# Causal masks written into the score banks by ScalarE instead of a TensorE matmul, with the order of work dealt anew

## The chip, the cores and the metric

One core of a Trainium2 chip. The metric is the device time of one execution in microseconds; the median of several is given. Engines are named as in the profile: PE (TensorE), DVE (VectorE), ACT (ScalarE), POOL (GpSimd) and SP (SyncE, which here only starts transfers).

## What is computed

A trunk of two layers on x with 256 tokens of width 1024: first native sparse attention with 16 heads in 4 groups, then an HGRN2 recurrence. In the core of the attention, for each block of 128 queries and each branch:

```python
ss = jnp.einsum('bqgrd,bqgmd->bqgrm', qb, k_sel).astype(jnp.float32) * scale
p_s = masked_softmax(ss, m_s)          # keys later than the query get -1e30
o_s = jnp.einsum('bqgrm,bqgmd->bqgrd', p_s.astype(v_sel.dtype), v_sel)
...
o = gb[..., 0:1] * o_c + gb[..., 1:2] * o_s + gb[..., 2:3] * o_w
...
x <- x + W_out( mixer(RMSNorm(x)) * silu(z) )
```

Here o_c comes from compressed blocks of 32 tokens, o_s from selected blocks of 64 (with 256 tokens all of them are selected), o_w from a sliding window. The second layer has the same frame with a gated linear recurrence as its mixer, and a norm ends the trunk.

## The kernel before

Weights stream in as f32. Each slice `raw` is split into two parts that TensorE multiplies at full speed: ACT copies it to `w_hi` (L871), DVE subtracts to `w_lo` (L1114). Each product of activations and weights is then three matmuls (hi by hi, hi by lo, lo by hi). These are most of PE's work; nearly all matmuls are issued by the helper `mm` at L587.

What PE does in which order is one list, `SCHEDULE`, made by `schedule()` from two strings, `ORDER` for the attention layer and `H_ORDER` for the second: each letter takes the next step of its kind. ACT, DVE and POOL walk the same list and do, at a step's place, what belongs to it: ACT and DVE never run ahead of an instruction of their own that waits. Some work is moved off its step's place by numbers: `SPREAD` and `LAG` say how many steps behind the previous use of the weight buffer `w_hi` and `w_lo` are made, `Z_LAG`, `PROD_LAG` and `CMP_LAG` move pieces of DVE's work, `HEAD` orders the splits of the first unit and `FIRST_LOADS` its transfers.

Kinds of step that matter here: `pa` and `pb` are pieces of projections (12 matmuls or 6); `stage` transposes rotated keys and queries (L689); `s` makes one score item; `pt` transposes its probabilities (L766) into bank 7 or 1 in turn; `pv` multiplies them with values; `sc` makes the scores against compressed keys, in two halves, `scT` and `pcT` go with them; `lev` is a level of the recurrence.

There are 24 score items (`ITEMS`, L63): 8 for the first block of queries (4 heads by 128 keys) and 16 for the second (2 heads by 256 keys). Each fills one PSUM bank of 128x512, banks 2 to 5 in turn (`S_BANKS`). A step `s` waits on PE until the bank's previous user is done (the semaphores `drained`), issues four k by q matmuls, and then adds the mask as a fifth: the identity `ident_b` by `tri_b`, a bf16 triangle of large negative numbers, into all 512 columns (first block, columns 0 to 511) or into the second half of each head's keys (256 columns):

```python
if i == 0:
    m = mm(ps[:], ident_b[:], bc(tri_b[:], 4, 1), False, True)
else:
    m = mm(ps[:].rearrange("p (r k q) -> p r k q", r=2, k=2)[:, :, 1], ident_b[:], bc(tri_b[:], 2, 1), False, True)
```

Then DVE finds the negated row maxima (`nmax`, L1362), ACT takes exponentials with row sums (L980), DVE the factors (`scl`, L1142 and L1145), POOL multiplies them in (`prob`, L500), PE transposes, and ACT or DVE copies the result out (L969 or L1374). Where a `pv` group ends DVE applies the gate (L1384), ACT and DVE split the result (L887, L1122).

Of the kernel before, what the change touches and what calls it, by code (L numbers as in the profile page):

```python
# [72 lines left out]
Z_LAG = 3  # L73
# [139 lines left out]
HEAD = [('h', 0, 0), ('h', 0, 1), ('w', 0), ('w', 1), ('h', 1, 0), ('h', 1, 1), ('w', 2), ('h', 0, 2), ('h', 0, 3), ('h', 1, 2), ('h', 1, 3), ('w', 3), ('w', 4), ('h', 0, 4), ('h', 0, 5), ('w', 5), ('h', 1, 4), ('h', 1, 5), ('w', 6), ('h', 0, 6), ('h', 0, 7), ('w', 7), ('h', 1, 6), ('h', 1, 7)]  # L213
FIRST_LOADS = [('x', 0, 0), ('x', 1, 0), ('w', 0), ('w', 1), ('w', 2), ('x', 0, 1), ('w', 3), ('x', 1, 1), ('w', 4), ('w', 7), ('w', 6), ('w', 5)]
# [8 lines left out]
SPREAD = {U_KW: (1, 0, 5, 2), U_Q0: (5, 0, 27, 21), U_Q1: (0, 67, 23, 54), U_Z0: (0, 0, 4, 0), U_Z1: (2, 8, 0, 7), U_O0: (19, 11, 5, 37), U_O1: (41, 79, 76, 147), V_V0: (1, 5, 1, 3), V_V1: (0, 0, 17, 40), V_F0: (0, 0, 36, 14), V_Q0: (17, 0, 43, 82), V_F1: (0, 4, 0, 2), V_Q1: (0, 3, 36, 13), V_Z0: (2, 0, 2, 3), V_Z1: (3, 0, 5, 53), V_O0: (3, 6, 0, 18), V_O1: (4, 2, 8, 7)}  # L223
GATED_LAG = 6
CMP_LAG = 3
GATED_AT = [max(LAST[("pv", job)], LAST[Z_GROUPS[-1]] + job) for job in range(4)]
LAG = {U_O0: 2, U_O1: 6, V_Z0: 0, U_Z0: 2, U_Q1: 7, V_O1: 0, V_Q0: 1, V_F1: 0, V_Z1: 7, V_F0: 9, V_V1: 1, U_Z1: 4, U_KW: 0, U_Q0: 0, V_V0: 0, V_O0: 4, V_Q1: 8}
SPLIT_HI_AT, SPLIT_LO_AT = split_places()


def program(nc, t_in, out):
    with ExitStack() as ctx:
# [352 lines left out]
        def _(pe):  # L585
# [18 lines left out]
            for n, (step, banks) in enumerate(SCHEDULE):  # L604
# [12 lines left out]
                if first and k > 0:  # L617

                    pe.wait_ge(drained[b], k)
# [64 lines left out]
                elif kind == "stage":  # L684
# [175 lines left out]
        def _(act):  # L860
# [33 lines left out]
            for n, (step, _) in enumerate(SCHEDULE):  # L894
                kind, key = step[0], bank_key(step)
                if LAST.get(key) == n:
                    ps = bk(key)
                    if step == ("hT", 0, 0, 0):
# [726 lines left out]
```

## Time and profile before

| | |
|---|---|
| median of 3 runs | 317.01 us (316.68 to 317.07) |
| the profiled execution | 316.97 us, span 314.8 us |
| mean granted TensorE clock | 0.995 |
| busy share of the span | PE 98%, DVE 76%, ACT 59%, POOL 15% |

The span runs from the first to the last instruction, 2.2 us less than the execution's own time. Busy shares say how full an engine is over the whole program; the slices say where; the chain that ended last says which engine's work set the end. Matmuls overlap in the records: the length of one is not what it costs PE, the distance between two starts in a row is.

### The profile page before, as it was taken

To read this page: it belongs to the slowest core of one execution; us is meant where nothing else is said; L and a number is where in the kernel's file an instruction comes from. 1 tells how busy PE (TensorE), PEld (TensorE's weight loads), DVE (VectorE), ACT (ScalarE), POOL (GpSimd) and SP (SyncE) were. 2 spreads that over 40 slices of the span, in tenths; PEclk is the share of its full clock that TensorE was granted. 3 is DMA by queue.
4 is the path that set the end of the run, shared out by engine and by line. 5 is a ranking of instruction groups with operands and counts; after the bars stand their busy time and mean duration, and the time that the engine had idled before them with its cause. 6 is when DMAs were issued, how large, how long until landed. Compare 5 with 4: busy or idle time off the path is not lost.

```text
span 314.8 us, 5857 instructions
## 1 busy us (share of the span) xinstructions
PE 307.0 (98%) x2228; PEld 261.5 (83%) x2228; DVE 239.4 (76%) x423; ACT 184.5 (59%) x391; POOL 46.3 (15%) x51
## 2 busy tenths in 40 slices
PE   8999999999999999999999999999999899999993
PEld 6799788878799897787688889999997678798882
DVE  2978993989889969998848825387598997488941
ACT  3883561477693776857446834757374106998432
POOL 1003001131311352456000100000000100132000
PEclk9999999999999999999999999999999999999997
DMA  7999999064802900070170984364573425001011
GB/s 219 397 369 359 294 367 368 7 262 104 165 2 70 200 1 2 0 269 0 67 271 0 346 309 130 144 220 149 174 260 114 155 79 193 1 3 67 2 67 67
DMA packets 27820, 49.34 MB, mean 157 GB/s; under 512 B 2377, under 2 KB 6737, under 8 KB 27793
## 3 DMA queue, kind: packets, MB, share of 16 engines
q1 hardware_dynamic: 24896, 44.32, 42.9%
q10 hardware_dynamic: 2384, 2.63, 2.6%
q0 software_dynamic: 512, 2.03, 1.7%
q8 instruction: 18, 0.29, 0.4%
q14 instruction: 10, 0.07, 0.1%
HBM read 47.92 MB, written 1.05 MB: 156 GB/s over the span
## 4 chain that ended last, share of the span: by engine, by line
PE 90%; DVE 7%; issue 2%; ACT 0%; DVEq 0%
PE bank L587 83%; PE bank L766 4%; DVE qk L1173 1%; DVE w_lo L1114 1%; PE bank L631 1%; PE bank L689 1%; DVE y_hg L1442 1%; PE bank L841 1%; DVE y_hg L1436 0%; DVE q L1289 0%; DVE prod L1184 0%; DVE qk L1186 0%; DVE y_hg L1430 0%; PE bank L744 0%; PE bank L739 0%
## 5 line engine op out<-in xcount | busy, mean ns | idle before, releaser
L1114 DVE TENSOR_TENSOR w_lo<-raw,w_hi 128x1024 fp32r<-128x1024 f32 (+1 forms) x80 | 87.3, 1143 | 21.8 <-ACT w_hi L871 21.6
L871 ACT ACTIVATE w_hi<-raw 128x1024 fp32r<-128x1024 f32 (+1 forms) x80 | 72.6, 966 | 15.7 <-PE bank L587 11.6
L587 PE MATMUL bank<-w_hi,h_hi 128*128 128x512 f32 x192 | 78.1, 407 | 0.8 <-DVE w_lo L1114 0.8
L587 PE MATMUL bank<-w_hi,h_lo 128*128 128x512 f32 x192 | 75.1, 391 | 0.0
L587 PE MATMUL bank<-w_lo,h_hi 128*128 128x512 f32 x192 | 75.1, 391 | 0.0
L587 PE MATMUL bank<-h_hi,w_hi 128*128 128x256 f32 x224 | 64.3, 287 | 0.0
L587 PE MATMUL bank<-h_lo,w_hi 128*128 128x256 f32 x224 | 63.4, 283 | 0.0
L587 PE MATMUL bank<-h_hi,w_lo 128*128 128x256 f32 x224 | 63.4, 283 | 0.0
L587 PEld LDWEIGHTS bank<-h_hi,w_hi 128*128 128x128 f32 x224 | 42.9, 192 | 1.1 <-issue 0.8
L587 PEld LDWEIGHTS bank<-w_hi,h_hi 128*128 128x128 f32 x192 | 36.1, 188 | 9.0 <-issue 2.1
L587 PEld LDWEIGHTS bank<-h_lo,w_hi 128*128 128x128 f32 x224 | 42.9, 192 | 0.3
L587 PEld LDWEIGHTS bank<-h_hi,w_lo 128*128 128x128 f32 x224 | 42.9, 192 | 0.0
L587 PEld LDWEIGHTS bank<-w_hi,h_lo 128*128 128x128 f32 x192 | 36.0, 188 | 7.8
L587 PEld LDWEIGHTS bank<-w_lo,h_hi 128*128 128x128 f32 x192 | 36.1, 188 | 6.8 <-DVE w_lo L1233 0.3
L980 ACT ACTIVATE prob<-bank,nmax 128x128 f32<-128x128 f32 (+1 forms) x64 | 26.2, 422 | 19.7 <-DVE nmax L1362 18.2
L500 POOL TENSOR_TENSOR prob<-prob,scl 128x512 f32<-128x512 f32 x24 | 25.9, 1079 | 38.5 <-DVE scl L1145 19.6
L1173 DVE TENSOR_TENSOR qk<-qk,ft 128x1024 f32<-128x1024 f32 x12 | 14.6, 1232 | 4.5 <-PE bank L587 4.5
L1362 DVE TENSOR_REDUCE nmax<-bank 128x2 f32<-128x512 f32 (+1 forms) x24 | 16.4, 681 | 0.2 <-PE bank L587 0.2
L587 PE MATMUL bank<-k,q 128*128 128x256 f32 x96 | 16.3, 301 | 0.0
L587 PEld LDWEIGHTS bank<-qk 128*64 128x64 f32 (+2 forms) x368 | 12.1, 136 | 3.2 <-issue 3.2
L766 PE MATMUL bank<-ident,prob 128*128 128x128 f32 x96 | 14.1, 275 | 0.0
L587 PEld LDWEIGHTS bank<-k,q 128*128 128x128 f32 x96 | 13.3, 191 | 0.9 <-issue 0.8
(207 smaller groups left out, 401.2 us busy)
## 6 DMA issues: line engine op xcount, KB each, us to landing
raw<-in_hg SPq DMA_DIRECT2D x16, 1024.0 KB, 7.0
raw<-in_nsa SPq DMA_DIRECT2D x10, 1024.0 KB, 8.2
raw<-in_nsa_out SPq DMA_DIRECT2D x8, 512.0 KB, 8.2
raw<-in_hg_out SPq DMA_DIRECT2D x4, 1024.0 KB, 6.2
raw<-in_nsa SPq DMA_DIRECT2D x2, 1120.0 KB, 7.2
raw<-in_nsa SPq DMA_DIRECT2D x8, 256.0 KB, 6.0
w<-in_w1k SPq DMA_DIRECT2D x2, 1024.0 KB, 12.8
w<-in_w1v ACTq DMA_DIRECT2D x2, 1024.0 KB, 7.1
```

The lines of the kernel that those rows point to most:

```text
L500: nc.gpsimd.tensor_tensor(v(pb_), v(pb_), bc(scl[:, it, 0:nb], 512 // nb, 2), ALU.mult).then_inc(scaled, 1)
L587: return nc.tensor.matmul(o, lhsT, rhs, start=start, stop=stop, skip_group_check=True)
L631: m = nc.tensor.transpose(ps[:, j * P:(j + 1) * P], src[:, c:c + P], ident[:])
L689: m = nc.tensor.transpose(ps[:, c * P:(c + 1) * P], rp[:, 2 + j % 2, c * P:(c + 1) * P], ident[:])
L766: m = nc.tensor.transpose(ps[:, c * P:(c + 1) * P], probs[:, prob_slot(it), c * P:(c + 1) * P], ident[:])
L841: m = nc.tensor.transpose(ps[:, j * P:(j + 1) * P], y_hg[:, c, col:col + P], ident[:])
L871: m = nc.scalar.activation(dst, src, ACT.Copy)
L980: m = nc.scalar.activation(probs[:, prob_slot(it), c * w:(c + 1) * w], ps[:, c * w:(c + 1) * w], ACT.Exp, bias=nmax[:, it, c:c + 1], accum ...
L1114: m = V.tensor_tensor(lo, src, hi.bitcast(F32), ALU.subtract)
L1173: V.tensor_tensor(both, both, factor, ALU.mult).then_inc(qk_up, 1)
L1362: V.tensor_reduce(nmax[:, it, 0:nb], ps[:].rearrange("p (a b) -> p a b", a=nb), AX.X, ALU.max, negate=True).then_inc(rowmax, 1)
L1442: V.copy_predicated(cut(dst), cut(bc(l_mask[:, lv - 1], 4, 1)), src).then_inc(taken(key), 1)
```

## The change

- The 24 mask matmuls and the bf16 identity are gone. A tile `mask_b` holds a zero half (set by POOL) and the triangle. ACT copies it into the score bank (`put_mask`) ahead of the k by q matmuls, which all accumulate onto it: the whole 512 columns, as four triangles for the first block, as zero and triangle for each of two heads for the second.
- `put_mask` waits on ACT for the drain of the bank's last use. PE's step `s` waits for `masked` in place of `drained`. The copies stand at `MASK_AT`, from the order of steps: right behind the last step of the bank's previous use, and never out of the items' own order. With four banks, the mask of item n+4 stands right behind the exponentials of item n. The masks of items 0, 1 and 2 stand in the projections ahead of the scores, those of 3 to 6 together behind the last `stage`.
- The four transposes of a `stage` step are issued as one accumulation group; they are the same four instructions.
- `ORDER`, `H_ORDER`, `HT_ORDER`, `HEAD`, `FIRST_LOADS`, `SPREAD`, `LAG`, `Z_LAG`, `PROD_LAG` and `CMP_LAG` have new values. `ACT_TURNS` (which transposed items ACT copies out), the gates' places and the scaling of probabilities are as before.

The diff, with the tables cut to a few of their lines:

```diff
-Z_LAG = 3
+Z_LAG = 4
...
-PROD_LAG = (5, 0)
+PROD_LAG = (4, 2)
...
-FIRST_LOADS = [('x', 0, 0), ('x', 1, 0), ('w', 0), ('w', 1), ('w', 2), ('x', 0, 1), ('w', 3), ('x', 1, 1), ('w', 4), ('w', 7), ('w', 6), ('w', 5)]
+FIRST_LOADS = [('x', 0, 0), ('w', 0), ('x', 1, 0), ('w', 1), ('w', 2), ('x', 0, 1), ('x', 1, 1), ('w', 4), ('w', 3), ('w', 7), ('w', 5), ('w', 6)]
...
-CMP_LAG = 3
+CMP_LAG = 2
...
+MASK_LAG = 0
+def mask_places():
+    places, at = {}, 0
+    for it in range(NI):
+        b, k = USES[("s", it)]
+        before = next(LAST[key] for key, use in USES.items() if use == (b, k - 1))
+        at = max(at, min(LAST[("s", it)] - 1, before + MASK_LAG))
+        assert at < LAST[("s", it)]
+        places.setdefault(at, []).append(it)
+    return places
+MASK_AT = mask_places()
...
-        ident_b = sb("ident_b", [P, P], BF16)
-        tri_b = sb("tri_b", [P, P], BF16)
+        mask_b = sb("mask_b", [P, 2, P], BF16)
...
-                if first and k > 0:
+                if kind == "s":
+                    pe.wait_ge(masked, step[1] + 1)
+                elif first and k > 0:
                     pe.wait_ge(drained[b], k)
...
-                        m = nc.tensor.transpose(ps[:, c * P:(c + 1) * P], rp[:, 2 + j % 2, c * P:(c + 1) * P], ident[:])
+                        m = nc.tensor.matmul(ps[:, c * P:(c + 1) * P], rp[:, 2 + j % 2, c * P:(c + 1) * P], ident[:], start=c == 0,
+                                             stop=c == 3, is_transpose=True, skip_group_check=True)
...
-                            mm(ps[:, r2 * S:(r2 + 1) * S], q2[:, h, i * P:(i + 1) * P], keys, r2 == 0 and part == 0, False)
-                    if i == 0:
-                        m = mm(ps[:], ident_b[:], bc(tri_b[:], 4, 1), False, True)
-                    else:
-                        m = mm(ps[:].rearrange("p (r k q) -> p r k q", r=2, k=2)[:, :, 1], ident_b[:], bc(tri_b[:], 2, 1), False, True)
+                            m = mm(ps[:, r2 * S:(r2 + 1) * S], q2[:, h, i * P:(i + 1) * P], keys, False, r2 == 1 and part == 1)
...
+            def put_mask(it):
+                b, k = USES[("s", it)]
+                act.wait_ge(drained[b], k)
+                if it == 0:
+                    act.wait_ge(mask_set, 2)
+                if ITEMS[it][0] == 0:
+                    dst, src = bank[b][:].rearrange("p (a q) -> p a q", a=4), bc(mask_b[:, 1], 4, 1)
+                else:
+                    dst, src = bank[b][:].rearrange("p (r k) -> p r k", r=2), bc(mask_b[:].rearrange("p k q -> p (k q)"), 2, 1)
+                nc.scalar.activation(dst, src, ACT.Copy).then_inc(masked, 1)
...
-                        nc.scalar.activation(ident_b[:], ident[:], ACT.Copy).then_inc(idents, 1)
...
-                        nc.scalar.activation(tri_b[:], tri, ACT.Copy).then_inc(idents, 1)
+                        nc.scalar.activation(mask_b[:, 1], tri, ACT.Copy).then_inc(mask_set, 1)
...
+                for it in MASK_AT.get(n, []):
+                    put_mask(it)
...
+            GP.memset(mask_b[:, 0], 0.0).then_inc(mask_set, 1)
```

What the tables do to the order, at three places. Lines are those of each kernel's own code: 18 to 27 higher in the changed one.

ACT from the third score item's exponentials on (`prob`), with the first half of the compressed scores (`s_c<-bank`), the queries of the last `stage` (`q`), weight splits (`w_hi`) and the tanh of the gate path (`bank<-zT`), before:

```order
L980 ACTIVATE prob,rsum<-bank,nmax 128x128 x4
L954 ACTIVATE s_c<-bank 128x512
L957 ACTIVATE lb<-lb 128x16
L927 ACTIVATE q<-bank 64x4x128 x2
L871 ACTIVATE w_hi<-raw 128x512 x6
L986 ACTIVATE bank<-zT 128x512
L980 ACTIVATE prob,rsum<-bank,nmax 128x128 x8
L961 ACTIVATE s_c<-s_c 128x16x16
L980 ACTIVATE prob,rsum<-bank,nmax 128x128 x4
L986 ACTIVATE bank<-zT 128x512
```

and now:

```order
L1005 ACTIVATE prob,rsum<-bank,nmax 128x128 x8
L979 ACTIVATE s_c<-bank 128x512
L982 ACTIVATE lb<-lb 128x16
L952 ACTIVATE q<-bank 64x4x128 x2
L905 ACTIVATE bank<-mask_b 128x512 x4
L1011 ACTIVATE bank<-zT 128x512
L885 ACTIVATE w_hi<-raw 128x512 x6
L1005 ACTIVATE prob,rsum<-bank,nmax 128x128 x4
L905 ACTIVATE bank<-mask_b 128x512
L1005 ACTIVATE prob,rsum<-bank,nmax 128x128 x4
L905 ACTIVATE bank<-mask_b 128x512
L986 ACTIVATE s_c<-s_c 128x16x16
```

The masks of items 3 to 6 and the tanh stand ahead of the six splits, and a mask behind each set of exponentials.

PE around the second half of the compressed scores (`q,kc_t`), with score items (`k,q`), transposes of probabilities (`ident,prob`), values (`prob_t,v_tok` and `p_ct`) and pieces of the z projection (`h_hi,w_hi` and the like), before:

```order
L587 MATMUL bank<-h_hi,w_lo 128x256
L587 MATMUL bank<-prob_t,v_tok 64x256 x2
L587 MATMUL bank<-q,kc_t 32x512 x4
L587 MATMUL bank<-k,q 128x256 x4
L587 MATMUL bank<-tri_b,ident_b 128x2x128
L766 MATMUL bank<-ident,prob 128x128 x4
L587 MATMUL bank<-h_hi,w_hi 128x256
L587 MATMUL bank<-h_lo,w_hi 128x256
L587 MATMUL bank<-h_hi,w_lo 128x256
L587 MATMUL bank<-h_hi,w_hi 128x256
```

and now:

```order
L780 MATMUL bank<-ident,prob 128x128 x8
L605 MATMUL bank<-k,q 128x256 x4
L605 MATMUL bank<-prob_t,v_tok 64x256 x4
L605 MATMUL bank<-p_ct,vc_hi 128x512
L605 MATMUL bank<-p_ct,vc_lo 128x512
L605 MATMUL bank<-q,kc_t 32x512 x4
L605 MATMUL bank<-k,q 128x256 x4
L605 MATMUL bank<-prob_t,v_tok 64x256 x2
L780 MATMUL bank<-ident,prob 128x128 x8
L605 MATMUL bank<-prob_t,v_tok 64x256 x2
```

The step stands later, behind the second group's last values, and transposes and the third group's values follow two steps behind it, where a mask and pieces of z followed. The first half of these scores moved too: of the z pieces around it two (24 matmuls) now stand ahead of it, none before.

DVE in the levels of the recurrence, with the decayed factors (`qk<-qk,ft`), the levels' results (`y_hg`) and weight splits (`w_lo`), before:

```order
L1442 COPY_PREDICATED y_hg<-l_mask,bank 128x64x2 x2
L1173 TENSOR_TENSOR qk<-qk,ft 128x2x256x2
L1442 COPY_PREDICATED y_hg<-l_mask,bank 128x64x2
L1114 TENSOR_TENSOR w_lo<-raw,w_hi 128x1024 x2
L1442 COPY_PREDICATED y_hg<-l_mask,bank 128x64x2
L1173 TENSOR_TENSOR qk<-qk,ft 128x2x256x2
L1114 TENSOR_TENSOR w_lo<-raw,w_hi 128x1024 x2
L1442 COPY_PREDICATED y_hg<-l_mask,bank 128x32x4 x2
L1173 TENSOR_TENSOR qk<-qk,ft 128x2x128x4
L1442 COPY_PREDICATED y_hg<-l_mask,bank 128x32x4 x2
L1173 TENSOR_TENSOR qk<-qk,ft 128x2x128x4
```

and now:

```order
L1141 TENSOR_TENSOR w_lo<-raw,w_hi 128x1024
L1469 COPY_PREDICATED y_hg<-l_mask,bank 128x64x2 x2
L1200 TENSOR_TENSOR qk<-qk,ft 128x2x256x2
L1469 COPY_PREDICATED y_hg<-l_mask,bank 128x64x2 x2
L1200 TENSOR_TENSOR qk<-qk,ft 128x2x256x2
L1141 TENSOR_TENSOR w_lo<-raw,w_hi 128x1024 x3
L1469 COPY_PREDICATED y_hg<-l_mask,bank 128x32x4 x2
L1200 TENSOR_TENSOR qk<-qk,ft 128x2x128x4
L1469 COPY_PREDICATED y_hg<-l_mask,bank 128x32x4 x2
L1200 TENSOR_TENSOR qk<-qk,ft 128x2x128x4
```

Four splits stood in two pairs; now one stands ahead of the second level and three together behind the two factors that follow.

## Rows read from the trace of the kernel before

**Rows 1.** the page's first part: busy time, share, instructions of each engine
```profile
span 314.8 us, 5857 instructions
PE 307.0 (98%) x2228; PEld 261.5 (83%) x2228; DVE 239.4 (76%) x423; ACT 184.5 (59%) x391; POOL 46.3 (15%) x51
```

**Rows 2.** the page's second part: tenths of busy time and clock by slice
```profile
PE   8999999999999999999999999999999899999993
PEclk9999999999999999999999999999999999999997
```

**Rows 3.** the page's fourth part: chain that ended last, by engine, by line
```profile
PE 90%; DVE 7%; issue 2%; ACT 0%; DVEq 0%
PE bank L587 83%; PE bank L766 4%; DVE qk L1173 1%; DVE w_lo L1114 1%; PE bank L631 1%; PE bank L689 1%; DVE y_hg L1442 1%; PE bank L841 1%; DVE y_hg L1436 0%; DVE q L1289 0%; DVE prod L1184 0%; DVE qk L1186 0%; DVE y_hg L1430 0%; PE bank L744 0%; PE bank L739 0%
```

**Rows 4.** busy time of each engine by stretch; columns in the first row
```profile
core 0: us, PE busy (x) PEld busy (x) DVE busy (x) ACT busy (x) POOL busy (x), PEclk, DMA share, GB/s
80.00:152.00 72.00, 71.80 (x561) 60.70 (x559) 62.77 (x139) 49.51 (x167) 27.82 (x26) 1.00 0.32 80
...
25.00:77.00 52.00, 52.00 (x318) 42.91 (x317) 44.63 (x81) 26.14 (x39) 9.34 (x7) 1.00 0.74 250
```

**Rows 5.** PE's instructions grouped by line and shape: count, busy us, mean ns, idle before
```profile
L587 PE MATMUL bank<-tri_b,ident_b 128*128 128x256 bf16 x16 | 4.5, 283 | 0.0
L587 PE MATMUL bank<-tri_b,ident_b 128*128 128x512 bf16 x8 | 3.1, 390 | 0.0
```

**Rows 6.** PE in order of time around 99 us: start, length, engine, line, operation
```profile
99.04 0.63 PE L587 MATMUL bank<-k,q 128*128 128x256 f32 x4
99.51 0.39 PE L587 MATMUL bank<-tri_b,ident_b 128*128 128x512 bf16 x1
...
99.86 0.28 PE L587 MATMUL bank<-h_lo,w_hi 128*128 128x256 f32 x1
99.97 0.28 PE L587 MATMUL bank<-h_hi,w_lo 128*128 128x256 f32 x1
```

**Rows 7.** ACT's instructions grouped by line and shape
```profile
L986 ACT ACTIVATE bank<-zT 128x512 f32<-128x512 f32 x4 | 2.4, 599 | 0.0
L871 ACT ACTIVATE w_hi<-raw 128x512 fp32r<-128x512 f32 x16 | 8.8, 624 | 4.3 <-PE bank L587 4.3
```

**Rows 8.** ACT in order of time around 105 us
```profile
105.35 0.61 ACT L986 ACTIVATE bank<-zT 128x512 f32<-128x512 f32 x1
105.87 0.38 ACT L980 ACTIVATE prob<-bank,nmax 128x128 f32<-128x128 f32 x1
```

**Rows 9.** PE in order of time around 83 us; in brackets wait and releaser
```profile
82.93 0.39 PE L587 MATMUL bank<-tri_b,ident_b 128*128 128x512 bf16 x1
83.53 1.06 PE L587 MATMUL bank<-q,kc_t 128*32 128x512 f32 x8 [0.20 <-DVE rp L1275]
```

**Rows 10.** ACT in order of time around 119 and 126 us
```profile
119.43 0.60 ACT L954 ACTIVATE s_c<-bank 128x512 f32<-128x512 f32 x1
...
126.03 0.63 ACT L887 ACTIVATE h_hi<-zT 128x512 fp32r<-128x512 f32 x1 [0.70 <-DVE zT L1384]
```

**Rows 11.** DVE in order of time around 123 and 125 us
```profile
122.67 0.68 DVE L1362 TENSOR_REDUCE nmax<-bank 128x2 f32<-128x512 f32 x1
...
125.31 0.69 DVE L1384 SCALAR_TENSOR_TENSOR zT<-bank,zT 128x512 f32<-128x512 f32 x1 [0.34 <-PE bank L587]
```

**Rows 12.** ACT in order of time, its first work on a weight load
```profile
6.80 1.30 ACT L905 ACTIVATE w_hi<-raw 128x512 fp32r<-128x512 f32 x2 [1.00 <-DMA raw<-in_nsa]
```

**Rows 13.** PE in order of time, the transposes of x in the head
```profile
6.58 1.34 PE L631 MATMUL bank<-ident,x_res 128*128 128x128 f32 x6
```

**Rows 14.** PE in order of time in the levels' stage
```profile
251.61 0.47 PE L587 MATMUL bank<-w_hi,h_hi 128*128 128x512 f32 x1 [0.79 <-DVE w_lo L1114]
```

**Rows 15.** DVE in order of time in the levels' stage
```profile
250.20 2.39 DVE L1114 TENSOR_TENSOR w_lo<-raw,w_hi 128x1024 fp32r<-128x1024 f32 x2
```

**Rows 16.** waits by engine and line: what for, us in total, times, longest
```profile
ACT prob L980 <- DVE nmax L1362: 18.2, 11, 4.0
```

More of the change, by code:

```diff
@@ L77 @@
 PROD_W = HD + HD // 2
-PROD_LAG = (5, 0)
+PROD_LAG = (4, 2)
 RECT_LV = (LAST_LV - 2, LAST_LV - 1)
-ORDER = 'HHHAABHBAHHHABBABABBAACDCCrBCDDDgxEEFkFFIgEGEIkKFKIKpIKgxgLppkpgkgJqqgsqqzssaztgzztzssbzztszszzzztcsssvvvvtztsstzzvastzstvvvttstsbstvvvvtsototsssscotsvvvvtstvvttottvvvvtovvooo'
-HT_ORDER = [(0, 1), (1, 0), (1, 1), (0, 2), (1, 2), (1, 3), (0, 3)]
+ORDER = 'HHHAABBHAHHBAHBABBBAAADCCCrBCDDDgxEEkGEFEFIkFFIgKKIpgIKKLgpxppggkqJgqksqqsszzagtzzzstzzstbszzzzszctsssvvvvtstzzttsvvszzttsvvasvttvstbtsostvvvvtsocssotstvvtssvvttottvvvvtovvooo'
+HT_ORDER = [(1, 1), (1, 0), (0, 1), (0, 2), (1, 2), (1, 3), (0, 3)]
 HT_BANKS = ((4, 5, 6, 7), (0, 1, 4, 5))
-H_ORDER = 'aaaabhhbbbcccchhddeeeeddffFFFfFfFFFQFQQQQQQQGGGGRGGGGRRRRRRRzzllllzlllzlzzllllzllllzllllzllllzzllzllzooxxzzzyyoommmyymnnnnrrsrrsss'
+H_ORDER = 'aaaabhbhbbcccchhddeeeedfdfFfFFFfFFFQFQQQQQGQQGGGGGGRGRRRRRRRzzzlllllllzlzllllzzllllzllllzllllzzzllllzoxozzzxyyoommmyymnnnnsrsrrrss'
 CMP_BANKS = ((1, 1, 7), (7, 6, 1))
@@ L220, in split_count @@
     return kk + 1 if u == 0 else KT + NQ * (u - 1) + kk // 2 + 1
-SPREAD = {U_KW: (1, 0, 5, 2), U_Q0: (5, 0, 27, 21), U_Q1: (0, 67, 23, 54), U_Z0: (0, 0, 4, 0), U_Z1: (2, 8, 0, 7), U_O0: (19, 11, 5, 37), U_O1: (41, 79, 76, 147), V_V0: (1, 5, 1, 3), V_V1: (0, 0, 17, 40), V_F0: (0, 0, 36, 14), V_Q0: (17, 0, 43, 82), V_F1: (0, 4, 0, 2), V_Q1: (0, 3, 36, 13), V_Z0: (2, 0, 2, 3), V_Z1: (3, 0, 5, 53), V_O0: (3, 6, 0, 18), V_O1: (4, 2, 8, 7)}
+SPREAD = {U_KW: (3, 0, 8, 21), U_Q0: (1, 67, 51, 42), U_Q1: (13, 61, 54, 65), U_Z0: (0, 1, 2, 4), U_Z1: (0, 9, 3, 6), U_O0: (18, 13, 6, 38), U_O1: (31, 49, 58, 126), V_V0: (0, 1, 2, 4), V_V1: (1, 2, 21, 83), V_F0: (0, 1, 1, 8), V_Q0: (49, 14, 63, 39), V_F1: (2, 0, 0, 43), V_Q1: (46, 0, 53, 33), V_Z0: (1, 5, 0, 1), V_Z1: (0, 21, 1, 84), V_O0: (8, 1, 6, 26), V_O1: (1, 4, 7, 1)}
 GATED_LAG = 6
-CMP_LAG = 3
+CMP_LAG = 2
 GATED_AT = [max(LAST[("pv", job)], LAST[Z_GROUPS[-1]] + job) for job in range(4)]
-LAG = {U_O0: 2, U_O1: 6, V_Z0: 0, U_Z0: 2, U_Q1: 7, V_O1: 0, V_Q0: 1, V_F1: 0, V_Z1: 7, V_F0: 9, V_V1: 1, U_Z1: 4, U_KW: 0, U_Q0: 0, V_V0: 0, V_O0: 4, V_Q1: 8}
+LAG = {U_O0: 4, U_O1: 13, V_Z0: 7, U_Z0: 0, U_Q1: 3, V_O1: 1, V_Q0: 4, V_F1: 5, V_Z1: 7, V_F0: 35, V_V1: 0, U_Z1: 5, U_KW: 0, U_Q0: 4, V_V0: 0, V_O0: 2, V_Q1: 16}
 SPLIT_HI_AT, SPLIT_LO_AT = split_places()
+MASK_LAG = 0
[9 more added lines that the diff above has]
+MASK_AT = mask_places()
 def program(nc, t_in, out):
@@ L360, in program @@
         taken_hi = sem("taken_hi")
-        idents = sem("idents")
+        mask_set = sem("mask_set")
+        masked = sem("masked")
         fold_set = sem("fold_set")
@@ L746, in _ @@
                     i, gp, g, rp_, br = ITEMS[step[1]]
-                    if step[1] == 0:
-                        pe.wait_ge(idents, 2)
                     if step[1] in STAGED:
@@ L1321, in _ @@
                         hf = HD // 2
-                        dve.wait_ge(idents, 2)
+                        dve.wait_ge(mask_set, 2)
                         step_(V.tensor_tensor(kcr[:, 0], ps[:, 0:HD], rope_c[:, 0], ALU.mult))
```

2 lines of the change are left out of this document (1 added, 1 removed).

## The prediction, made before the changed kernel was run

> **What bounds the kernel now.** First the busy shares: PE is busy 307.0 of 314.8 us, DVE 76%, ACT 59% [rows 1]. Then the slices: PE stands at 8 or 9 tenths in every slice but the last and the granted clock at 9 tenths or more in all but the last, so nothing is to be had from the clock [rows 2]. Then the chain that ended last: PE has 90% of it, DVE 7%, and one line of PE, the helper that issues nearly every matmul, 83% [rows 3]. A kernel like this gets shorter in two ways: PE is given less to do, or one of its few short waits goes. And it gets longer as soon as ACT or DVE comes late for a step of PE. So the second thing to read is how full these two are where the change works, from the first score item to the last: in 80 to 152 us PE is busy 71.80 of 72, DVE 62.77 (87%) and ACT 49.51 (69%) [rows 4]. ACT has 22.5 us left there, DVE 9.2.
>
> The profiled execution took 316.97 us and the median is 317.01, so the sum below is made from 317.0; the span is 2.2 us shorter, and I leave that difference as it is.
>
> **The masks leave PE.** Each of 24 score items ends with a matmul of `tri_b` against `ident_b`: 8 of 512 columns and 16 of 256 [rows 5]. Their mean durations (390 and 283 ns) overlap with their neighbours, so I take the distance between starts. Around the item at 99 us: four k·q matmuls start at 99.04, the mask is recorded at 99.51, and the second matmul behind it starts at 99.86 [rows 6]. Plain 256-column matmuls follow each other there every 0.12 us (99.86, 99.97), so the first one behind the mask really began at about 99.74, and the whole step took 0.70 = 4 x 0.12 + 0.22. A wide mask costs 0.22 us, a narrow one, half as many columns and of the width of the k·q ones, 0.12. Removed: 8 x 0.22 + 16 x 0.12 = 3.68 us, all of it on PE's path, in stretches where PE has no gap.
>
> **The masks on ACT.** 24 copies of 128x512 from SBUF into a score bank. The nearest row is the tanh of the z gate, which also writes 128x512 to PSUM: 599 ns alone [rows 7]; ahead of another instruction the next one starts after 0.52 us (105.35 to 105.87) [rows 8]. I take 0.55, between 0.52 and 0.63, so 13.2 us in all (12.5 to 15). Three of them stand ahead of 80 us; 21 x 0.55 = 11.6 us go into the stretch of 49.5 busy us, which is now 72 - 3.7 = 68.3 long: 61.1 of 68.3, 89%. What hides them: mask n+4 stands behind exp n and has three more items' time before its bank is used, about 3 us of PE work, so the copies themselves are never late by the order. What they cost if that cover is gone is their 0.55 us each on whoever waits for ACT. The Trainium skill ("ScalarE: Activation LUTs", What ACT_TABLE_LOAD costs) gives an instruction with immediate scale and bias 186 ns + 0.833 ns a column, some 93 ns of it overlapped in a row; by it, as an estimate, a copy is 613 or 520 ns and the 24 are 12.5 us, so the sum would stay. The 599 ns row agrees with it.
>
> **What waits behind a mask.** A mask waits on ACT for the drain of the bank's last use, and everything behind it on ACT waits too. At the start mask 1 stands at a place where its bank is drained only some 2 us later; ACT has nothing due for PE in that time, cost 0. Mask 3 to 6 stand in one row ahead of a tanh and six 512-wide splits; item 3 is then ready with about 0.2 us to spare, by the durations in [rows 7]; cost 0 (0 to 0.3).
>
> **The order dealt anew.** I went through PE's order with the measured length of each step and put down where a partner comes later than PE.
> (a) Before, PE waits ahead of the first compressed scores: the last mask starts at 82.93, would end its share at 83.15, and the scores start at 83.53 after a wait for DVE's rope [rows 9]. That is 0.38 us lost. In the new order two pieces of z (12 x 0.12 = 1.4 us each) stand in between: -0.38.
> (b) The compressed scores' second half uses bank 7, as the transposes do. Before, the bank's next user (item 8's transposes) comes four steps later, one of them a 1.4-us piece of z; now (item 10's) it comes after two. ACT must copy the scores out first (0.60 [rows 10]), and ahead of that copy stands the split of the gated sum (0.63), which itself waits for DVE; before, ACT waited 0.70 us for that [rows 10]. From the end of these scores PE has 0.48 + 0.47 us of work, while the split ends after some 0.5 us and the copy 0.60 later at the best, so at least 0.2 is lost, and with DVE late by some 0.4 us 0.6. I take +0.6 (0.2 to 1.5). No row shows this wait; that is why the bounds are wide.
> (c) The next group of values starts two steps behind the end of the group before, whose bank DVE's gate must empty; before, eight steps lay between. The gate takes 0.69 us and can have a 0.68-us maximum ahead of it [rows 11], against 1.5 us of PE's work: +0.35 (0 to 0.8), about half of that maximum's time. Smaller: the compressed probabilities 0.1, item 12's transposes 0.25. Together (b) and (c) +1.3 (0.2 to 2.5).
> (d) The head: the first weights now come second and the second half of x third. The third load was usable at 6.80 [rows 12]; PE took up the second half of x about 6.58 [rows 13]. So those transposes begin 0.2 later, while the weights no longer hold up what follows: +0.1 (-0.3 to 0.3).
> (e) 25 to 77 us: PE is busy 52.00 of 52.00 before [rows 4]; two `w_hi` splits moved behind a copy that waits have next to no reserve: +0.1 (0 to 0.4).
> (f) The levels of the recurrence: before, PE waits 0.79 us for DVE's `w_lo` [rows 14], because the two splits stood ahead (2.39 us [rows 15]). Now one split stands earlier, and three stand ahead of the fourth level. From the end of the third level's factors DVE needs 3 x 1.2 + 0.5 + 1.2 = 5.3 us to the fourth's, and PE has about 4.3 us of its own there, two weight pieces and half a level: a new wait of about 1.0; for the level's second half it is 0.5 + 1.2 against 1.0, so 0.7 more. Against that the old 0.79 goes, one more weight piece runs ahead of the levels, where PE is free to take it, and two changes between levels and weights fall away (0.2 to 0.3 us each by the step at 250 us). By hand the stage ends about where it did: -0.2 (-0.9 to 0.9). The stage transposes of the rotated keys and queries in one group are the same four instructions: 0.
>
> **Sum.** -3.68 - 0.38 + 1.3 + 0.1 + 0.1 - 0.2 = -2.76: 317.0 - 2.8 = 314.2 us.
>
> **Rivals.**
> (1) No new wait: DVE and ACT reorder in the slack that I counted too tightly. -3.68 - 0.38 - 0.2 = -4.3: 312.7. For it: before, DVE at nearly the same load leaves PE only 0.2 us idle in 72 [rows 4]. Against it: three partners now have under 0.3 us of reserve.
> (2) Given back: each of the 24 items comes 0.12 us late, since both partners are now near 90% (DVE 62.8 of 68.3 is 92%). 24 x 0.12 = 2.9, with the sum above 317.1. For it: ACT's exponentials waited 18.2 us for DVE's maxima [rows 16], so the two run in each other's pace, and a mask between two exponentials delays whatever follows. Against it: those 18.2 us fall on 11 waits of 24 items, so ACT has that room ahead of nearly every second item. The Trainium skill (same page, Rules for kernel authors) puts plain element work on VectorE rather than on ScalarE; by that rule the masks sit on the wrong engine and the time would be this rival's; the rows speak against it here, as DVE is the fuller of the two.
> (3) Slower: a mask copy into a bank costs far more than 0.55 us, since each stands alone behind a wait and overlaps with no neighbour. ACT has 68.3 - 49.5 = 18.8 us, of which some 4 can't be filled (it waits there for transposes and values of PE). So from (18.8 - 4) / 21 = 0.70 us a mask ACT is the bound, from 0.83 the 2.8 us are gone, and at 0.9 it is 21 x 0.2 = 4.2 us late: 314.2 + 4.2 = 318.4. Against it: 599 ns in the nearest row, 0.52 in a row.
> (4) The step does not get shorter by what the mask took, because the four k·q matmuls then wait for their own weight loads: only the 16 narrow masks' 1.9 us are saved, +1.3 for the waits, -0.4 and the small ones: 316.0. Against it: the splits' matmuls of the same width run every 0.12 us with the same loads.
>
> **How the numbers follow.** Forecast 0.58, rival (1) 0.18, (2) 0.10, (3) 0.06, (4) 0.08. A measurement of this kernel tells 0.2% from no change, 0.63 us. Faster: forecast (all but its last part), (1), (4): 0.83. Within 0.2%: most of (2), 0.08. Slower: (3) and the rest, 0.09. The range takes in (1) and (4) and the high end of the waits: 314.2 + 1.2 + 0.3 + 0.9 = 316.6, and below 312.7 with the head's 0.3: 312.4 to 316.6.
>
> **What would show it.** No `tri_b` rows on PE; 24 copies of 128x512 on ACT with a mean near 0.60 us (over 0.8: rival 3). PE's busy time in the score stretch 3.7 lower; k·q steps of 0.48 us (0.6 or more: rival 4). No wait of the first compressed scores on the rope; a wait of 0.2 to 1 us of a transpose on ACT's copy near 125 us; a wait near lev4 for `qk`, none at lev2. If the waits of PE in 80 to 150 us add up to over 3 us the forecast is wrong by rival (2), if under 0.5 by rival (1). The weakest step is (b) with (c), since no row shows them.

## The result and the profile after

The changed kernel takes 317.45 us (median of 20 runs, 316.53 to 318.95), the kernel before in the same comparison 316.78 (20 runs). The ratio is 1.0026, 95% interval 1.0017 to 1.0035: some 0.8 us slower (the medians differ by 0.7), where 2.8 us faster was forecast and 316.6 was the upper end of the range. The mask matmuls are gone, and the time that they took was not gained.

The page of the changed kernel, its first part, the clock by slices, and the first line of the chain that ended last:

```profile
PE 304.1 (96%) x2204; PEld 258.1 (82%) x2204; DVE 240.2 (76%) x423; ACT 197.1 (62%) x414; POOL 47.2 (15%) x52
...
PEclk9999999999999999999999999999999999999998
...
PE 68%; DVE 17%; ACT 8%; issue 4%; DMA 2%; SPq 0%; DVEq 0%; ACTq 0%
```

PE is 2.9 us less busy than in [rows 1], the clock is the same, and the span is 0.6 us longer (315.4). The chain tells why: PE had 90% of it in [rows 3], now 68%, with DVE at 17% and ACT at 8%. The kernel went from one that PE sets alone to one in which the three engines hand the end to each other.

Where along the way? PE's first score item began at 76.8 us before and at 77.4 now, its last group of values at 153.5 and now at 154.1, and the difference stays 0.6 from there to the end. So 0.6 us were lost ahead of the scores, and the score stretch itself, from which all the gain was to come, is as long as it was (76.8 us from the one start to the other), with the same work in it but for the masks. The stretch from 80 to 152 us in the view by stretches, to set beside [rows 4]:

```profile
80.00:152.00 72.00, 69.50 (x534) 57.90 (x532) 62.84 (x141) 61.63 (x189) 29.00 (x26) 1.00 0.29 72
```

PE is busy 69.5 us instead of 71.8, ACT 61.6 instead of 49.5. The score items themselves did get shorter. PE in order of time around two of them, a step without the mask:

```profile
94.65 0.64 PE L605 MATMUL bank<-k,q 128*128 128x256 f32 x4
95.12 0.60 PE L780 MATMUL bank<-ident,prob 128*128 128x128 f32 x4
95.56 0.60 PE L761 MATMUL bank<-ident,s_c 128*128 128x128 f32 x4
95.92 0.72 PE L605 MATMUL bank<-k,q 128*128 128x256 f32 x4
96.47 0.28 PE L605 MATMUL bank<-h_hi,w_hi 128*128 128x256 f32 x1
```

From 94.65 to 95.12 are 0.47 us, the 4 x 0.12 of the prediction. What came in place of the masks are PE's waits above all, here all that its list of waits shows:

```profile
PE bank L605 <- DVE qk L1200: 1.3, 2, 0.9
PE bank L605 <- DVE rp L1222: 1.2, 1, 1.2
PE bank L605 <- DVE zT L1411: 1.0, 1, 1.0
PE bank L652 <- DMA x_res<-in_x: 0.5, 1, 0.5
PE bank L780 <- ACT s_c L979: 0.5, 1, 0.5
PE bank L780 <- DVE prob_t L1401: 0.5, 1, 0.5
PE bank L710 <- DVE q L1316: 0.4, 1, 0.4
PE bank L766 <- DVE prob_t L1401: 0.4, 1, 0.4
```

The second row (the start of the program) and 0.2 of the first (the levels) were there before; the wait for x is new, but the head ends only 0.1 us later. The gate (`zT`), the copy of the compressed scores (`s_c`), two copies of probabilities and the queries ahead of the first item are new too, 2.8 us, in or just ahead of the scores. In the scores the list shows 2.4 us, where some 3.7 must have been lost if the masks were worth what the prediction says. It counts a wait from the end of the record before, and a record of 0.28 us stands where the next start would follow after 0.12, so it can leave out the first 0.16 us of a wait; [rows 9] has 0.20 in the list where the prediction counts 0.38 lost. Another part is the new order's, see the experiment on the order. ACT's mask copies in its list by shape, then ACT in order of time around two of them:

```profile
L905 ACT ACTIVATE bank<-mask_b 128x512 f32<-128x512 bf16 x24 | 14.2, 600 | 8.2 <-DVE rp L1302 4.8 <-DVE q L1316 2.9
```

```profile
119.14 0.20 ACT L1005 ACTIVATION_READ_ACCUMULATOR prob<-bank,nmax 128x1 f32 x1
119.37 0.60 ACT L905 ACTIVATE bank<-mask_b 128x512 f32<-128x512 bf16 x1
...
122.17 0.60 ACT L905 ACTIVATE bank<-mask_b 128x512 f32<-128x512 bf16 x1
122.71 0.58 ACT L1011 ACTIVATE bank<-zT 128x512 f32<-128x512 f32 x1
```

The copy is 600 ns, as the tanh of [rows 7]. But it begins 0.23 us after the start of the last instruction of the exponentials, where the next exponentials follow at 0.09: the drain that it waits for is signalled by those exponentials themselves. So it is with 17 of the 24 masks; other copies, which don't wait for the exponentials (`prob_t`), follow at 0.09 too. With 0.54 to the next instruction such a mask costs ACT 0.54 + 0.14 = 0.68 us, not 0.55; the seven others, once their banks are free, 0.52 to 0.62.

### The profile page after: what moved, and what is told of

It is laid out like the page before. It is cut to its first block, busy times and chain, and to the rows that moved or that the text cites. A ratio compares the mean times of both kernels' runs of the same rounds, so it can differ in the third digit from the quotient of the medians.

```text
span 315.4 us, 5834 instructions
## 1 busy us (share of the span) xinstructions
PE 304.1 (96%) x2204; PEld 258.1 (82%) x2204; DVE 240.2 (76%) x423; ACT 197.1 (62%) x414; POOL 47.2 (15%) x52
## 4 chain that ended last, share of the span: by engine, by line
PE 68%; DVE 17%; ACT 8%; issue 4%; DMA 2%; SPq 0%; DVEq 0%; ACTq 0%
PE bank L605 64%; DVE w_lo L1141 4%; ACT prob L1005 4%; DVE nmax L1389 2%; DVE qk L1200 2%; DMA x_res<-in_x 2%; PE bank L780 1%; PE bank L652 1%; DVE prob_t L1401 1%; ACT w_hi L885 1%; DVE q L1316 1%; ACT bank L905 1%; PE bank L710 1%; DVE y_hg L1469 1%; PE bank L855 1%
## 5 line engine op out<-in xcount | busy, mean ns | idle before, releaser
L605 PE MATMUL bank<-h_hi,w_hi 128*128 128x256 f32 x224 | 63.6, 284 | 0.0
L518 POOL TENSOR_TENSOR prob<-prob,scl 128x512 f32<-128x512 f32 x24 | 27.0, 1127 | 38.5 <-DVE scl L1172 20.9
L905 ACT ACTIVATE bank<-mask_b 128x512 f32<-128x512 bf16 x24 | 14.2, 600 | 8.2 <-DVE rp L1302 4.8
```

What stands on the lines that cost most here:

```text
L518: nc.gpsimd.tensor_tensor(v(pb_), v(pb_), bc(scl[:, it, 0:nb], 512 // nb, 2), ALU.mult).then_inc(scaled, 1)
L605: return nc.tensor.matmul(o, lhsT, rhs, start=start, stop=stop, skip_group_check=True)
L905: nc.scalar.activation(dst, src, ACT.Copy).then_inc(masked, 1)
```

## Experiments

Each time below is a median; beside it stands the kernel before, run together with it, and the ratio of the two with its 95% interval.

Two theories at first. A: the copies on ScalarE give the gain back. B: the new order does, with or without copies. Four kernels complete a table of three ways to mask by two orders.

**Masks left out, old order.** The fifth matmul is gone, and the fourth ends the group; no causal mask is applied.

```diff
-mm(..., keys, r2 == 0 and part == 0, False)
-m = mm(ps[:], ident_b[:], bc(tri_b[:], 4, 1), False, True)
+m = mm(..., keys, r2 == 0 and part == 0, r2 == 1 and part == 1)
```

> The kernel before with its 24 mask matmuls left out and nothing put in their place (no causal mask is applied). It prices the matmuls by themselves. If the prediction's first term is right, 3.7 us less than the kernel before (313.1 us beside 316.8). If the step of a score item is bound by something else (rival 4), 1.9 us less or under.

315.28 us beside 316.77, ratio 0.9953 (0.9941 to 0.9966): 1.5 us, under the lower of the two values. The step does shrink (the 16 narrow ones from 0.68 to 0.56 us in the middle, and behind most of the wide ones PE is 0.22 to 0.23 us earlier), so it is not rival 4. PE's list of waits and the score stretch in that run:

```profile
PE bank L587 <- DVE rp L1191: 1.2, 1, 1.2
PE bank L587 <- DVE rp L1271: 0.9, 1, 0.9
...
PE bank L587 <- ACT p_ct L960: 0.5, 1, 0.5
PE bank L587 <- ACT prob_t L965: 0.4, 1, 0.4
...
80.00:152.00 72.00, 69.92 (x542) 59.08 (x543) 63.64 (x141) 51.23 (x169) 27.85 (x26) 1.00 0.31 80
```

PE's wait for the rope (`rp L1271`, 0.2 in [rows 9]) grew to 0.9, and waits for ACT's copies appear that PE's own work had hidden. From 80 to 152 us PE now stands idle for 2.1 us (72 - 69.92) where it was 0.2 in [rows 4]. The matmuls were cover for DVE and ACT.

**Masks left out, new order.** The changed kernel without `put_mask`; PE waits for `drained`, the first k·q matmul starts the group, and again no causal mask is applied.

```diff
-                for it in MASK_AT.get(n, []):
-                    put_mask(it)
```

> The changed kernel with the 24 mask copies left out, PE waiting for the banks itself (no causal mask is applied). Theory A, the copies on ScalarE are what takes the gain back: 3 us or more below the changed kernel, about 314. Theory B, the new order has the new waits with or without the copies: within 1 us of the changed kernel, 316.5 or more.

316.31 beside 316.77, ratio 0.9988 (0.9977 to 0.9999). The copies cost 1.1 us in the new order; without them it is still 1.0 us behind the old order without masks. PE's waits in the scores are the same four as in the changed kernel:

```profile
PE bank L605 <- DVE zT L1406: 1.0, 1, 1.0
...
PE bank L763 <- DVE prob_t L1396: 0.5, 1, 0.5
PE bank L777 <- ACT s_c L976: 0.5, 1, 0.5
PE bank L777 <- DVE prob_t L1396: 0.4, 1, 0.4
```

So these four belong to the new order, and stand there without a single copy. The wait for the queries (`q`) is not among PE's waits here: that one came with the copies, and the first score item begins at 77.0 us instead of 77.4.

**Copies, old order.** The changed kernel with every table of the kernel before.

```diff
-ORDER, HT_ORDER, H_ORDER, HEAD, FIRST_LOADS, SPREAD, LAG, Z_LAG, PROD_LAG, CMP_LAG: the new values
+the same names: the values of the kernel before
```

> The mask copies on ScalarE with every table of the kernel before (old order, old splits). Theory A (copies cost, order is neutral): as slow as the changed kernel or slower, 317 to 319. Theory B (the new order costs): the matmuls' 3.7 us come out less 1 us at the most, 313 to 314.

327.37 beside 316.77, ratio 1.0336 (1.0322 to 1.0351): 10.6 us slower, far above both expectations. ACT in order of time at two places, and one stretch of all engines:

```profile
93.76 2.16 ACT L905 ACTIVATE bank<-mask_b 128x512 f32<-128x512 bf16 x4 [1.46 <-DVE q L1316]
...
101.24 0.60 ACT L905 ACTIVATE bank<-mask_b 128x512 f32<-128x512 bf16 x1
104.64 0.37 ACT L1005 ACTIVATE prob<-bank,nmax 128x128 f32<-128x128 f32 x1 [2.80 <-DVE nmax L1389]
```

```profile
110.00:125.00 15.00, 12.77 (x89) 10.03 (x88) 10.62 (x28) 14.72 (x52) 7.29 (x7) 0.89 0.39 77
```

ACT idles where a mask waits for its bank (1.46 us) or the exponentials for DVE's maxima (2.80), then has no free moment in 110 to 125 us while PE is busy 12.8 of 15. PE's granted clock is 0.89 on average there: in this execution it stood at the lower of its two levels, 1.2 GHz, from 114.0 to 117.4 us, behind four microseconds in which PE was busy 2.3. That is not the cause of the loss: this execution, with a mean clock of 0.990, took 327.37 us, and the four others, with 0.995 to 0.998, took 327.20 to 327.59. From 80 to 152 us no engine is full (PE is busy 64.5, ACT 56.3, DVE 55.7), so that it is the items that come late on their way through the engines; this is a reading of the trace, not tested by itself.

**The new order, masks on PE.** The kernel before with the ten new values.

```diff
-the ten tables of the kernel before
+the ten new values, masks by matmul as before
```

> The new tables with the masks still made by PE matmuls. Theory A (the order is neutral, it was dealt to fit the copies): within 1 us of the kernel before, 316 to 318. Theory B (the order costs): 2 to 4 us slower than the kernel before, 319 to 321.

319.02 beside 316.77, ratio 1.0073 (1.0059 to 1.0086): 2.3 us slower, as theory B has it. The table of medians:

| masks by | old order | new order |
|---|---|---|
| PE matmul | 316.8 (the kernel before) | 319.0 |
| nothing | 315.3 | 316.3 |
| ACT copy | 327.4 | 317.45 (the changed kernel) |

Neither theory holds alone. A copy in place of a matmul costs 10.6 us in the old order and gains 1.6 in the new; the new order costs 2.3 us with matmuls, 1.0 without masks, and is what makes the copies bearable (it saves 9.9 there). The changed kernel is the sum, 2.3 - 1.6.

The traces say where this time lies. What follows the last group of values takes 161.2 to 161.3 us in all six. From the first score item to that group PE takes 76.8 us in the kernel before, 75.3 without masks, 76.2 without masks in the new order, 76.8 in the changed kernel, 78.9 with matmuls in the new order and 85.1 with copies in the old one. So the order costs 0.9 us in the scores without masks, and only 0.3 of them are longer waits in the trace. Another part is in the order itself: the value steps (`v` in `ORDER`) form ten runs instead of eight. Where k·q follows k·q PE's starts are 0.12 us apart; into a run of values it is 0.20 to 0.33, and out of it 0.31 to 0.38, waits not counted. All these together are 4.0 us before and 5.1 now; two runs more thus cost, as an estimate, 1.1 - 4 x 0.12 = 0.6 us.

**What in a copy costs: its time or its wait?** Copies of two columns at the same places of the old order, so that no causal mask is applied.

```diff
-nc.scalar.activation(dst, src, ACT.Copy).then_inc(masked, 1)
+nc.scalar.activation(bank[b][:, 0:2], mask_b[:, 0, 0:2], ACT.Copy).then_inc(masked, 1)
```

> The old order with 24 copies on ScalarE at the same places and behind the same waits, but only 2 columns wide (so no causal mask is applied). Full copies cost 12.1 us there beside no masks at all (327.4 and 315.3). Theory T, the time of the copies on ScalarE is the cost: about 24 x 0.35 us of ScalarE less, and at least two thirds of the 12.1 us are gone, 317 to 319. Theory W, the waits for drained banks hold up what stands behind them on ScalarE: 322 us or more.

319.70 beside 316.94, ratio 1.0089 (1.0076 to 1.0103): 7.7 of the 12.1 us went with the columns, a little less than the two thirds that theory T asks for. The other 4.4 belong to 24 instructions of 173 ns and to what waits behind them. The time of the copies is the larger part, the waits are no small one.

**How much more does ACT hold?** A second copy into a spare tile ahead of each mask, in the new order.

```diff
+nc.scalar.activation(dst2, src, ACT.Copy).then_inc(spare_done, 1)
 nc.scalar.activation(dst, src, ACT.Copy).then_inc(masked, 1)
```

> The changed kernel with one more copy of the same 512 columns, into SBUF, just ahead of each mask copy: 24 x 0.55 = 13 us more for ScalarE. The first copies cost 1.1 us (316.3 without, 317.45 with). If ScalarE still has reserve in the new order, 318.5 to 319.5. If it is at its limit in most of the score stretch, half of the 13 us or more appears: 324 or more.

324.32 beside 316.94, ratio 1.0230 (1.0216 to 1.0244): 6.9 us more than the changed kernel, half of the added 13. A small part goes with the granted clock: the two executions with a mean of 0.990 took 324.5 and 324.7 us, the two with 1.000 took 323.6 and 324.1. The score stretch and the first of PE's waits:

```profile
80.00:152.00 72.00, 64.88 (x485) 54.30 (x484) 56.38 (x126) 67.68 (x195) 23.55 (x22) 0.98 0.28 69
```

```profile
PE bank L782 <- ACT prob_t L1003: 2.5, 2, 1.7
PE bank L782 <- ACT s_c L988: 1.4, 1, 1.4
PE bank L768 <- DVE s_c L1200: 1.3, 1, 1.3
```

The first copies cost 1.1 us for 17 x 0.68 + 7 x 0.53 = 15.3 us of ACT, the next ones about 0.5 us a microsecond: the first had taken most of the reserve that ACT had in this order.

**The two waits that the prediction named.** The second half of the compressed scores eight steps earlier.

```diff
-ORDER = '...vvvvtstzzttsvvszzttsvvasvttvst...'
+ORDER = '...vvvvtstzzttsvvaszzttsvvsvttvst...'
```

> The changed kernel with one step of TensorE's order moved: the second half of the compressed scores eight steps earlier, ahead of score item 12, so that two pieces of z stand between it and the next use of bank 7. If the prediction's step (b) and (c) name the cause of the two waits there (1.04 and 0.50 us in the changed kernel), 1 to 1.5 us less, 316.0 to 316.5. If VectorE's queue is late there whatever stands ahead of it, the waits move and the time stays within 0.4 us of 317.45.

317.39 beside 316.94, ratio 1.0011 (1.0002 to 1.0019). The second answer: PE's wait for `s_c` is gone, the one for the gate is not (1.19 us instead of 1.04). PE's rows with a wait, in the scores:

```profile
125.51 0.65 PE L605 MATMUL bank<-prob_t,v_tok 128*64 128x256 f32 x4 [1.19 <-DVE zT L1411]
137.83 0.66 PE L766 MATMUL bank<-ident,s_c 128*128 128x128 f32 x4 [0.51 <-DVE prob_t L1401]
149.60 0.66 PE L780 MATMUL bank<-ident,prob 128*128 128x128 f32 x4 [0.46 <-DVE prob_t L1401]
```

Why DVE's gate is late shows in the changed kernel, the end of PE's group and then DVE in order of time:

```profile
122.34 0.40 PE L605 MATMUL bank<-p_ct,vc_lo 128*128 128x512 f32 x1
```

```profile
117.23 3.20 DVE L1141 TENSOR_TENSOR w_lo<-raw,w_hi 128x1024 fp32r<-128x1024 f32 x2
120.35 0.68 DVE L1389 TENSOR_REDUCE nmax<-bank 128x2 f32<-128x512 f32 x1
...
121.81 1.28 DVE L1401 COPY prob_t<-bank 128x512 f32<-128x512 f32 x2
123.01 0.68 DVE L1389 TENSOR_REDUCE nmax<-bank 128x2 f32<-128x512 f32 x1
...
123.88 0.68 DVE L1526 SCALAR_TENSOR_TENSOR zT<-bank,zT 128x512 f32<-128x512 f32 x1
124.69 0.69 DVE L1411 SCALAR_TENSOR_TENSOR zT<-bank,zT 128x512 f32<-128x512 f32 x1
```

DVE has no pause longer than 0.13 us from the splits at 117 to the gate at 124.69, whose input PE had ready at 122.74. Not one 0.68-us maximum stood ahead of it, as the prediction had it, but a whole backlog.

**Some masks on ACT, old order.** Seven copies where ACT is idle in the profile before; the other items keep their matmul.

```diff
+ON_ACT = (7, 8, 13, 14, 15, 19, 20)
+MASK_AT = {89: [7], 94: [8], 112: [13], 120: [14, 15], 141: [19, 20]}
```

> The old order with 7 of the 24 masks copied by ScalarE, at places where it is idle in the profile of the kernel before (items 7, 8, 13, 14, 15, 19, 20), and 17 left on TensorE. That takes 0.22 + 6 x 0.12 = 0.94 us from TensorE. With the old order's reserve gone as in the run without masks, 40% of it comes out: 316.3 to 316.5 beside 316.8; if the copies hold up ScalarE even there, 317 or more.

316.72 beside 316.94, ratio 0.9999 (0.9990 to 1.0008): no difference. 0.94 us of PE's work gone and no gain that can be told, though the copies themselves hold PE up hardly anywhere (its list of waits has one new entry, 0.2 us for `p_ct`). This kernel also issues the transposes of a `stage` as one group, which thus costs nothing that can be told.

**The wait at the first compressed scores.** One step later, in three kernels: the kernel before, the old order without masks, and with seven copies.

```diff
-ORDER = '...sqqzssaztg...'
+ORDER = '...sqqzsszatg...'
```

> The kernel before with one move in TensorE's order: the first compressed scores one step later, behind a further piece of z (1.4 us). The prediction's step (a) priced TensorE's wait for the rope ahead of them at 0.38 us. If the step holds: 0.3 to 0.4 us less than the kernel before, 316.4 to 316.5 beside 316.8. If waits on VectorE only move on: no difference.

> The same move in the old order with the masks left out (no causal mask is applied). There the wait for the rope was 0.90 us. The matmuls were worth 1.5 us there instead of 3.7. If that wait is a part of the missing 2.2 us: 0.7 to 0.9 less than 315.28, 314.4 to 314.6. If VectorE sets the pace of the whole stretch: the next steps wait instead, 315.1 or more.

> The same move with 7 masks copied by ScalarE where it is idle and 17 on TensorE, all old tables otherwise. A candidate that beats both kernels: if the 0.9 us of seven matmuls were eaten by waits that the move takes away, 316.0 or less; if not, as the kernel before, 316.5 to 317.

317.04 beside 316.73, ratio 1.0007 (0.9997 to 1.0017); 315.03, ratio 0.9945 (0.9933 to 0.9957), where it was 0.9953 without the move; 316.69, ratio 0.9994 (0.9985 to 1.0003). No gain that can be told in any of them. In the run without masks the 0.9-us wait for the rope is gone, and PE's list of waits has a new row right behind it:

```profile
PE bank L762 <- POOL prob L500: 1.0, 1, 1.0
```

These are the transposes of the first item, which now wait for POOL's scaling: the wait is passed on to the next partner, at its full size. In the kernel before, 0.2 us for the rope became 0.4 for POOL.

**The masks of items 0 and 1.** In the changed kernel, ACT's first two copies, then DVE, then PE, each in order of time:

```profile
62.04 0.60 ACT L905 ACTIVATE bank<-mask_b 128x512 f32<-128x512 bf16 x1 [2.41 <-DVE rp L1302]
64.99 0.60 ACT L905 ACTIVATE bank<-mask_b 128x512 f32<-128x512 bf16 x1 [2.34 <-DVE rp L1302]
65.52 1.13 ACT L885 ACTIVATE w_hi<-raw 128x512 fp32r<-128x512 f32 x2
```

```profile
66.69 2.50 DVE L1141 TENSOR_TENSOR w_lo<-raw,w_hi 128x512 fp32r<-128x512 f32 x4 [1.74 <-ACT w_hi L885]
```

```profile
75.14 0.63 PE L710 MATMUL bank<-ident,rp 128*128 128x128 f32 x4 [0.42 <-DVE q L1316]
```

The splits stand behind the masks on ACT, DVE idles 1.74 us for them, and is late with the queries 8 us on.

```diff
+MASK_AT[66] = MASK_AT.pop(58) + MASK_AT.pop(60)
```

> The changed kernel with the second half of the compressed scores eight steps earlier and with the masks of items 0 and 1 put some steps later on ScalarE (behind the last split of that unit instead of ahead of three of them). In the changed kernel these two stand 4.8 us waiting for their banks, the splits behind them come late, and TensorE waits 0.42 us for the queries ahead of item 0. The prediction gave this a cost of 0. If it is not: 0.4 us less than the 317.39 of the kernel with the one move, 317.0; if it is: no difference.

317.01 beside 316.73, ratio 1.0010 (1.0002 to 1.0019), against 1.0011 for the kernel with the one move. In the trace PE's wait for `q` is gone, and the first score item begins at 76.7 us instead of 77.4. The medians say 0.4 us, the ratios to the kernel before say nothing; the time does not decide it. The run without copies in the new order, where the first item began at 77.0, speaks for a cost of about 0.4.

**Which engine is the next bound?** Six more copies of transposed probabilities moved from DVE to ACT in the old order without masks, and six moved from ACT to DVE in the kernel before.

```diff
-ACT_TURNS = (4, 7, 10, 11, 12, 13, 16, 19, 22)
+ACT_TURNS = (3, 4, 5, 7, 8, 10, 11, 12, 13, 14, 16, 17, 19, 20, 22)   # the first
+ACT_TURNS = (11, 13, 22)                                              # the second
```

> The old order with the masks left out (no causal mask is applied), and six more of the transposed probabilities copied out by ScalarE instead of VectorE: 6 x 0.6 = 3.6 us less for VectorE in the score stretch, as much more for ScalarE. Theory D, VectorE sets the pace once the mask matmuls are gone (it is busy 63.7 of 72 us): 0.7 to 1.5 us less than 315.0 to 315.3, about 314. Theory L, the way of each item through the engines sets it (no engine is full): within 0.4 us of 315.2, or slower, since ScalarE answers later.

> The kernel before with six more of the transposed probabilities copied out by VectorE instead of ScalarE: 6 x 0.6 = 3.6 us more for VectorE (62.8 of 72 us so far). Theory D, VectorE is the next bound right under TensorE: 2 us or more slower, 318.7 or more. Theory L: within 1 us of 316.8, since ScalarE is relieved by as much.

The first: 316.48 beside 316.68, ratio 0.9987 (0.9976 to 0.9997), that is 1.1 us slower than without the move. The second: 318.10, ratio 1.0041 (1.0027 to 1.0055), 1.3 to 1.4 us slower. Both directions lose, 0.3 to 0.4 us for a microsecond moved; the first is what theory L left open, the second lies between the two theories. So DVE is not simply the next bound, nor is ACT with its 52 of 72 us: in the first run DVE is busy 4.4 us less, and PE waits for it more. Its score stretch, and the first of PE's waits:

```profile
80.00:152.00 72.00, 69.17 (x538) 58.50 (x537) 59.20 (x134) 52.49 (x174) 27.82 (x26) 1.00 0.32 81
```

```profile
PE bank L587 <- DVE prob_t L1370: 1.3, 1, 1.3
```

This fits a reading by which it counts when an item's next step comes up in an engine's queue, more than how full the engine is; no run tests that reading apart from others.

No version that applies the mask beat the kernel before by more than the intervals can tell; the nearest were the two with seven copies.

## Why the prediction failed, point by point

The sum had -3.68 for the masks, +0.92 for the order and 0 for the copies. Taken in this sequence the runs have -1.49, +1.03 and +1.14, together +0.68.

- **The masks leave PE, -3.68, "all of it on PE's path".** This is the step that failed most. The work does leave PE, and the price of a mask was right, but leaving the masks out altogether brings 1.5 us in the old order. PE had 90% of the chain, and its partners stood right behind it: of the 2.2 us that are missing, 1.9 are idle time of PE in the scores that was not there before. Rival 1's argument, that PE had only 0.2 us idle in 72, was read the wrong way round: PE's fullness hid how late its partners already were. In the new order the same matmuls are worth 2.7 us (319.0 to 316.3).
- **The masks on ACT, hidden.** The copy's length was right, its price was 0.68 instead of 0.55 us for the 17 that wait for the exponentials just ahead of them. The Trainium skill ("ScalarE: Activation LUTs", What ACT_TABLE_LOAD costs) has instructions in a row overlap by some 93 ns; in the trace it is 60 ns behind a mask (0.60 long, next after 0.54) and none ahead of one that waits for the exponentials. Hidden they were not: 1.1 us in the new order, 12.1 in the old one, beside no masks. The load of ACT was predicted almost to the tenth (61.1; 61.6 measured in the 72 us), in part by luck, as each copy kept ACT longer than was assumed. So the step that failed is the conclusion from a load of under 90% to a cost of 0.
- **Mask 1, cost 0.** The trace shows PE waiting 0.42 us at the end of that thread; the first score item is 0.6 us late in all, and 0.2 in the new order without copies. "ACT has nothing due for PE" overlooked the splits behind the mask, which DVE waits for and PE through it.
- **(a), -0.38.** The wait went as forecast, and its time did not: a like move in the kernel before gains nothing that can be told (1.0007).
- **(b) and (c), +0.6 and +0.35.** Both waits are there, 0.50 and 1.04 us. The third and fourth (0.37 and 0.46, both behind DVE's copies) were not named with their cause. The sum of the four, 2.4 us, is at the upper bound of 2.5, by the list and without the part that it leaves out. They are the order's own, as forecast: they stand in the run without copies too. Moving the one step removes 0.50 of it and gains nothing that can be told.
- **(d) to (f), near 0.** Head and levels: 0.1 us later at 25 us, and the same distance at the start and at the end of the levels. The waits of the levels came as described (1.3 us for `qk`, none for `w_lo`).
- **The order as a whole** was taken as +0.9; without masks it measures +1.0, with masks on PE +2.3, as putting the matmuls back takes 1.0 us from PE's idle time in the scores of the new order, and 1.9 in the old one. That +0.9 and +1.0 are so close is luck: the waits came out larger, and there was no term for the two more runs of values, an estimated 0.6 us.
- **Rivals.** Rival 2 (given back, 317.1) is what happened, though not as an even 0.12 us an item: about 1.5 us of reserve, a price of the new order, and a price of the copies. It had a chance of 0.10. By the prediction's own sign it should not have been this rival: the listed waits of PE in the scores are 2.4 us, not over 3, at least in part because that list leaves out a part of each wait. Its neighbour, rival 3, has the point from which ACT decides at 0.70 us a mask; the measured 0.68 lies right below it, and the doubled copies, at 1.2, cost 6.9 us more. The Trainium skill (same page, Rules for kernel authors) puts `relu`, `max`, `min`, `add` and `mul` on VectorE rather than on ScalarE; the prediction read that as a rule for the mask copies too. No run put them on VectorE, and six other copies moved to VectorE in the kernel before cost 1.3 us.

What stays open: how the 1.0 us of the new order without masks divide between its waits and its runs of values beyond the estimate, and whether the 0.4 us at the first two masks can be had as time.

## What to carry to other kernels

That an engine is 98% busy and has 90% of the chain does not prove that its work is worth its time: leave the work out, without a replacement, and measure that first. Here this one kernel would have said that about 1.5 us were to be had in the old order, before any copy was written. And price work that is moved to an engine with 70% load not at zero but by what stands behind it in that engine's queue; in these runs a microsecond more of queue cost 0.3 to 0.8 us, and only 0.1 in an order that was dealt around it and had its own price.

## What was not expected of the hardware

An instruction of ACT that waits for a semaphore set by the instruction ahead of it on the same engine starts 0.23 us after the start of that one's read-out instead of 0.09. That it is this wait is shown by its neighbours: a copy of two columns in the same place starts as late, and a copy that does not wait for the exponentials follows at 0.09. With 17 masks it is 2.4 us of ACT that no list of busy times shows. Else the instructions took what their nearest rows before had said: 600 ns for the copy into PSUM from bf16, 599 for the tanh from f32.
